# Retention: the squares of the prompt output are taken on ScalarE and summed on VectorE instead of GpSimd

**Profiler page.** One profiled execution on the slowest core, in us unless ns is written; L12 is line 12 of the kernel. 1 busy time (PEld: TensorE's weight loads), 2 busy tenths in 40 slices (PEclk: granted clock), 3 DMA queues, 4 the chain that ended last, 5 costly groups with the idle time before them and its releaser, 6 DMA issues.

```text
span 1472.6 us, 27775 instructions
## 1 busy us (share of the span) xinstructions
PE 1448.3 (98%) x11689; PEld 1421.9 (97%) x11689; DVE 724.9 (49%) x872; ACT 478.9 (33%) x555; POOL 185.2 (13%) x196
## 2 busy tenths in 40 slices
PE   7999999999999999999999999999999999999997
PEld 7989999999999999999999999989999999999997
DVE  5663544444443333476585783885444444442223
ACT  5432333222231221245264362563232222321111
POOL 0011130000000111113014041032210000000221
PEclk9999999999999999999999999999999999999998
DMA  6221122222222222646255273462222222212231
GB/s 240 87 85 71 58 86 86 85 97 103 85 77 79 79 98 97 238 140 225 87 193 171 85 240 125 144 230 86 85 86 86 92 108 85 85 68 86 91 99 59
DMA packets 32382, 165.95 MB, mean 113 GB/s; under 512 B 3920, under 2 KB 6240, under 8 KB 20672
## 3 DMA queue, kind: packets, MB, share of 16 engines
q1 hardware_dynamic: 21936, 126.90, 24.8%
q0 software_dynamic: 10384, 38.16, 7.4%
HBM read 140.46 MB, written 24.59 MB: 112 GB/s over the span
## 4 chain that ended last, share of the span: by engine, by line
PE 96%; DVE 2%; ACT 1%; issue 0%; POOL 0%; DMA 0%; DVEq 0%; SPq 0%; ACTq 0%
PE ps L1399 84%; PE ax L1767 2%; PE ax L1749 1%; PE ax L1776 1%; PE ps L1903 1%; PE ax L1417 1%; PE ps L1494 1%; PE ax L1696 1%; PE ax L1734 0%; PE ax L1574 0%; PE ax L1424 0%; PE ax L1788 0%; PE ax L1399 0%; PE ps L1472 0%; PE ax L1571 0%
## 5 line engine op out<-in xcount | busy, mean ns | idle before, releaser
L1399 PE MATMUL ps<-h_hi,whi 128*128 128x260 f32 x2400 | 488.9, 285 | 0.2 <-DVE eq L755 0.2
L1399 PE MATMUL ps<-h_hi,wlo 128*128 128x260 f32 x2400 | 484.9, 284 | 0.0
L1399 PE MATMUL ps<-h_lo,whi 128*128 128x260 f32 x2400 | 484.1, 283 | 0.0
L1399 PEld LDWEIGHTS ps<-h_hi,whi 128*128 128x128 f32 x2400 | 373.1, 189 | 4.3 <-issue 2.0
L1399 PEld LDWEIGHTS ps<-h_hi,wlo 128*128 128x128 f32 x2400 | 371.3, 189 | 0.0
L1399 PEld LDWEIGHTS ps<-h_lo,whi 128*128 128x128 f32 x2400 | 370.7, 189 | 0.0
L366 ACT ACTIVATE whi<-raw 128x2048 fp32r<-128x2048 f32 (+1 forms) x119 | 210.6, 1770 | 488.9 <-PE ps L1399 481.7
L739 DVE TENSOR_TENSOR wlo<-raw,whi 128x2048 fp32r<-128x2048 f32 (+1 forms) x119 | 254.3, 2137 | 126.7 <-ACT whi L366 126.5
L755 DVE TENSOR_TENSOR t<-ps,rstd 128x520 f32<-128x520 f32 x108 | 75.5, 699 | 273.6 <-PE ps L1399 268.8
L1399 PE MATMUL ps<-hid_hi,whi 128*128 128x260 f32 x660 | 133.2, 283 | 0.0
L1399 PE MATMUL ps<-hid_hi,wlo 128*128 128x260 f32 x660 | 132.7, 282 | 0.0
(11 more groups left out here) (273 smaller groups left out, 1604.0 us busy)
## 6 DMA issues: line engine op xcount, KB each, us to landing
raw<-in_w_f SPq DMA_DIRECT2D x44, 1024.0 KB, 4.8
raw<-in_w_oi SPq DMA_DIRECT2D x24, 1024.0 KB, 4.9
raw<-in_w_d SPq DMA_DIRECT2D x32, 704.0 KB, 4.0
sring<-in_ret_in POOLq DMA_DIRECT2D x32, 512.0 KB, 4.8
out_ret_s<-sring POOLq DMA_DIRECT2D x32, 512.0 KB, 3.2
raw<-in_w_oo SPq DMA_DIRECT2D x8, 1024.0 KB, 4.9
raw<-in_w_e SPq DMA_DIRECT2D x7, 1024.0 KB, 4.9
raw<-in_w_eo SPq DMA_DIRECT2D x4, 1024.0 KB, 4.8
```

Source lines behind the costliest of these rows:

```text
L1399: ins = pe.matmul(dst[t], lhs(a, kw), rhs[b][:, kx, HT * t:HT * t + HT], start=(first and n == 0 and q == 0), stop=(last and n == len(ks_) ...
```

**Timings so far.**

| what | value |
|---|---|
| median of 3 executions | 1471.52 us (1468.33 to 1474.19) |
| profiled execution: its own time, its span | 1474.14 us, 1472.6 us |
| busy over the span: PE, DVE, ACT, POOL | 98%, 49%, 33%, 13% |
| chain that ended last, by engine | PE 96%, DVE 2%, ACT 1% |
| stretch of head 0 (589 to 687 us): PE, DVE, ACT, POOL busy | 97.93, 59.84, 45.09, 20.76 us |
| stretch of head 1 (687 to 785 us): the same | 98.00, 63.90, 44.63, 20.25 us |
| stretch of head 2 (785 to 882 us): the same | 97.00, 63.96, 44.86, 20.91 us |
| PE clock granted in all of them | 1.00 |
| GpSimd's squares L1320, its adds L1323 | 16 of 1071 ns, 12 of 1555 ns |

**Computes.**

```python
def retention_mixer(h, s_ret, pos0, w_in, w_out):
    proj = h @ w_in
    q, k, v, g = jnp.split(proj, [...], axis=-1)
    ...
    o, s_new = gated_linear_recurrence(qh, kh, heads(v, RET_DV), log_a, s_ret)
    o = rms_norm(o).astype(h.dtype)          # y = o * rsqrt(mean(o * o) + EPS), per head and token
    o = o.transpose(0, 2, 1, 3).reshape(B, L, RET_V_WIDTH) * jax.nn.silu(g)
    return o @ w_out, s_new
```

**Modification.** For every head, ScalarE squares block q of `o32` into `tmp[q]` after it has written it, in its own instruction stream: squares 0 and 1 around the copy of block 1, square 2 after the copy of block 3, square 3 after the last decode step. VectorE adds `tmp[1]`, `tmp[2]` and `tmp[3]` to `tmp[0]` (which is `t0`): the first two at the end of the head, the third in the next head after its first tile, or after the last head between two low parts of `o`. GpSimd's squares and adds of the prompt are gone; its small squares of the decode columns stay.

```diff
--- before.py
+++ after.py
@@ -663,19 +663,28 @@
                     act.activation(o32[:, ds(4 * hh + q, 1), 0:NP_].rearrange("p a n -> p (a n)"), ax[q % 2][:],
                                    ACT.Copy).then_inc(r_pvc, 1)
 
+                def square(q):
+                    act.wait_ge(r_pvc, 4 * hh + q + 1)
+                    settled()
+                    act.activation(tmp[q][:, 0:NP_], o32[:, ds(4 * hh + q, 1), 0:NP_].rearrange("p a n -> p (a n)"),
+                                   ACT.Square).then_inc(r_sq if q else r_acc, 1)
+
                 def state(q):
                     act.wait_ge(r_st, 2 * hh + q + 1)
                     act.activation(rst[:, q, :], ax[q][:], ACT.Copy).then_inc(r_stc, 1)
 
                 pv(0)
                 decay(hh, 5)
+                square(0)
                 pv(1)
+                square(1)
                 silu(3)
                 sum_hi(hh, 4)
                 q_first(hh, 5)
                 decay(hh, 6)
                 pv(2)
                 pv(3)
+                square(2)
                 sum_hi(hh, 5)
                 q_first(hh, 6)
                 decay(hh, 7)
@@ -686,6 +695,7 @@
                 if last:
                     out_hi(1)
                 q_first(hh, 7)
+                square(3)
                 state(1)
 
             head(0)
@@ -1041,6 +1051,11 @@
                 dve.wait_ge(r_gd, 4 * hp + q + 1)
                 dve.tensor_tensor(o, o, rs[:], ALU.mult).then_inc(r_on, 1)
 
+            def add_square(hh, q):
+                dve.wait_ge(r_acc, 5 * hh + q)
+                dve.wait_ge(r_sq, 5 * hh + q)
+                dve.tensor_tensor(t0[:, 0:NP_], t0[:, 0:NP_], tmp[q][:, 0:NP_], ALU.add).then_inc(r_acc, 1)
+
             def new_state(hh, b):
                 dve.wait_ge(r_vb, 8 * hh + b + 1)
                 dve.wait_ge(r_g, 8 * hh + b + 1)
@@ -1087,6 +1102,7 @@
                         sum_lo(hh - 1, 7)
                     taken(m0 + t, (M_OI + t) % 2, halves(rv, t))
                     if t == 0 and not first:
+                        add_square(hh - 1, 3)
                         lo(C_OI + 6 * (hh - 1) + 7, 1, W_FULL)
                     if t == 1:
                         chunk(0)
@@ -1201,6 +1217,7 @@
                     lo(C_OO + 1, 1, W_FULL)
                 sequence(5)
                 sequence(6)
+                add_square(hh, 1)
                 if last:
                     out_lo(0)
                     new_state(hh, 7)
@@ -1209,6 +1226,7 @@
                     q_sum(hh, 7)
                 else:
                     sequence(7)
+                add_square(hh, 2)
 
             head(0)
             with dve.Fori(1, HEADS - 1) as hh:
@@ -1219,6 +1237,8 @@
             sum_lo(HEADS - 1, 7)
             for n in range(3, 7):
                 out_lo(n)
+                if n == 4:
+                    add_square(HEADS - 1, 3)
             for q in range(4):
                 finish_gate(HEADS - 1, q)
             out_lo(7)
@@ -1308,20 +1328,6 @@
                 pool.dma_start(sring[:, b % 4, :, :].rearrange("p t n -> p (t n)"),
                                io["ret_in"][ds(4 * b + hh, 1)].rearrange("a p n -> p (a n)")).then_inc(r_in[b % 4], 16)
 
-            def squares_prompt(hh, q):
-
-                src = o32[:, ds(4 * hh + q, 1), 0:NP_].rearrange("p a n -> p (a n)")
-                if q == 0:
-                    pool.wait_ge(r_sg, 4 * hh + 4)
-                else:
-                    pool.wait_ge(r_acc, 5 * hh + q)
-                pool.wait_ge(r_pvc, 4 * hh + q + 1)
-                dst = (t1 if q else t0)[:, 0:NP_]
-                pool.tensor_tensor(dst, src, src, ALU.mult).then_inc(r_sq if q else r_acc, 1)
-                if q:
-                    pool.wait_ge(r_sq, 5 * hh + q)
-                    pool.tensor_tensor(t0[:, 0:NP_], t0[:, 0:NP_], t1[:, 0:NP_], ALU.add).then_inc(r_acc, 1)
-
             def squares_decode(hp):
 
                 pool.wait_ge(r_acc, 5 * hp + 4)
@@ -1353,8 +1359,6 @@
                         pool.wait_ge(r_p, 4 * hh + 4)
                         pool.sem_inc(s_pstep, 1)
                         pool.dma_start(dec[:], io["dec"][ds(hh + 1, 1)].rearrange("a p n -> p (a n)")).then_inc(r_d, 16)
-                    for q in {5: (0, 1), 6: (2,), 7: (3,)}.get(b, ()):
-                        squares_prompt(hh, q)
 
                 pool.wait_ge(r_stc, 2 * hh + 2)
                 pool.sem_inc(s_pstep, 1)
```

**Effect.** Run time stayed within half a per cent, down by 0.27%.

| | before | after |
|---|---|---|
| median of the executions | 1471.3 us (20 executions) | 1467.77 us (20 executions) |
| ratio after / before, 95% interval | | 0.9973 (0.9964 to 0.9982) |
| profiled execution: span | 1472.6 us | 1465.9 us |
| busy over the span: DVE, ACT, POOL | 724.9, 478.9, 185.2 us | 719.8, 485.2, 149.2 us |

The kernel became faster by about 4.0 us by the ratio (2.6 to 5.3 us by the interval); the two medians differ by 3.5 us.

A forecast was written before the change was run, and what follows sets the result against it. TensorE was taken to bound the retention stage; 1.6 us less waiting and 0.5 to 1.5 us more on ScalarE's account made about 0.6 us less, predicted as 1471.0 us, range 1467.0 to 1474.5 us.

The forecast's parts named there:

- TensorE bounds the stage: Retention stage: TensorE is busy practically throughout, 113.13 of 116.00 us in the last head's stretch, so only its idle time can return.
- GpSimd's reads stretch VectorE: End of last head: a low part of o takes 1.80 us beside GpSimd's squares and adds, 0.69 us without, some five times.
- the wait of 1.6 us for a low part of o: Last head: TensorE's wait for VectorE, expected to go as VectorE's chain shortens by some 4 us.
- The last head gives back 1.6 us: Last head: the gain counted in the sum, TensorE's wait for a low part of o, 1.6 us less.
- At most 2.87 us can come back: Last head's stretch: TensorE's idle time, 2.87 us, taken as the most that the change can give back.
- ScalarE's squares cost up to 0.5 us of waiting in each of the first three heads: Before the copy of block 2: 1.16 us added against 0.66 us of slack, up to 1.5 us for three heads.
- The other side: ScalarE's squares also delay decode steps: 2.3 us in each of four heads, 9 us, 1480.7 us; slower by over 0.5%: 0.03.

**Why the range held, and where the sum was off.**

The cause of the gain: in the last head GpSimd's squares and adds read SBUF while VectorE's instructions with two SBUF inputs ran, and stretched those from about 0.7 us to between 1.6 and 2.0 us. VectorE there makes the low parts of the split fp32 values for which TensorE waits, 1.61 us at the longest; that wait is gone after the change. With the squares on ScalarE the piece from the last head's first transpose of `v` to the mean over its squares fell from 79.87 to 76.93 us. With the new scheme in the last head alone it was 76.95 us, in the other three heads alone 79.85 us. With GpSimd's arithmetic put back in the last head, its result read by nobody, it was 81.07 us; with memsets of similar length in its place, which only write, 76.93 us. The kernel became faster by 0.27% (0.18% to 0.36%), 1467.77 against 1471.3 us.

The range of 1467.0 to 1474.5 us held by its width, with 0.8 us to spare at its lower end, and not by its sum: 0.6 us of gain was forecast and called too small to measure, and 3.5 us came, which 20 executions of each kernel did show. The mechanism of the gain was right; its size and the cost set against it were not, and both errors went the same way.

Point by point:

- **TensorE bounds the stage, so the change can give back only its waits.** Right in kind: VectorE and GpSimd lost 5.1 and 36.0 us of busy time and the kernel 4 us.
- **GpSimd's reads stretch VectorE, and without them the wait of 1.6 us for a low part of o goes.** Right. The wait is gone, and the two runs with work put on GpSimd show the mechanism. From the first stretched instruction to the end of the low part for which TensorE waits, VectorE took 13.96 us before (972.00 to 985.96 us) and 10.33 after (967.93 to 978.26 us): 3.6 us less, where some 4 us was forecast: six instructions were stretched (some five in the forecast), and two adds of 0.68 us came in. The 1.80 us and 0.69 us that the forecast set side by side belong to two different low parts, not to the same one, but the first of them did take 0.70 us after the change. The Trainium skill says in "SBUF — State Buffer", section "Who interferes with whom", that a VectorE instruction with two SBUF inputs contends with a GpSimd instruction that reads SBUF and not with one that only writes it. This case's traces agree: an instruction with two SBUF inputs that takes 0.75 us alone took 1.96 us beside squares and stayed 0.75 us beside memsets. VectorE's update of the decode state, with one input in PSUM, took 1.40 to 1.41 us for two instructions with squares beside it and without.
- **The last head gives back 1.6 us.** Mis-sized: it gave back 2.94 us. Each pause of TensorE costs more than its idle row says. Across the wait of 1.61 us the pairs of matmuls on either side start 2.02 us apart, where 0.24 us is usual, and the next pair comes 0.34 us later instead of 0.24: 1.88 us lost.

```profile
983.99 0.40 PE L1399 MATMUL ps<-o_hi,wlo 128*128 128x260 f32 x2
986.01 0.51 PE L1399 MATMUL ps<-o_hi,whi 128*128 128x260 f32 x2 [1.61 <-DVE o_lo L1068]
986.35 0.41 PE L1399 MATMUL ps<-o_lo,whi 128*128 128x260 f32 x2
```

Two further short pauses, which the forecast put at nothing, cost about 0.55 and 0.51 us: one has an idle row of 0.27 us, the other has none, but its matmuls start 0.51 us apart instead of 0.24. Both stand ahead of a decode output and are gone after the change. 1.88 + 0.55 + 0.51 = 2.94 us.
- **At most 2.87 us can come back, TensorE's idle time in the last head.** This bound fell: 2.94 us came back in the last head although 0.90 us of idle time is left there, and 3.5 us in the stage. Part of a pause is booked as busy time. The row of a pair lasts 0.40 us while pairs start 0.24 us apart, so rows overlap by 0.16 us when nothing is waited for, and the idle row of a pause does not count the overlap that is lost; after the pause the next pair comes another 0.10 us late. The same 555 matmuls were busy 77.00 us before and 76.03 after. The Trainium skill says in "TensorE: Matmul & The Clock Gate", section "Step-by-step: what each phase is for", that the drain of one matmul overlaps the fill of the next when they follow each other closely. By that rule a pause loses the overlap once, and the rows agree in direction: the long pause lost 0.27 us beyond its idle time.
- **ScalarE's squares cost up to 0.5 us of waiting in each of the first three heads, 0.5 to 1.5 us in sum.** Wrong: no wait for ScalarE appeared there, and those heads became 0.56 us shorter for another reason, given below. The forecast set 1.16 us of squares against 0.66 us between the end of ScalarE's copy of block 2 of `prob @ v` and TensorE's next use of its PSUM bank, but did not look for idle time of ScalarE ahead of that copy. In head 1 there was some, in the kernel before:

```profile
772.23 0.60 ACT L663 ACTIVATE o<-ax 128x512 f32 x1 [0.22 <-PE ax L1767]
...
774.25 0.72 ACT L570 ACTIVATE acc<-sring,qs 128x512 f32<-128x512 f32 x1 [0.38 <-DVE sring L1049]
```

After the change there is at most 0.12 us between these instructions, and in the stream a square takes 0.52 us from start to start, not 0.62:

```profile
773.44 0.62 ACT L669 ACTIVATE t<-o 128x512 f32 x1
773.96 0.62 ACT L575 ACTIVATE th<-acc 128x512 fp32r<-128x512 f32 x1
```

Two squares of 0.52 us less 0.60 us of idle time leave the copy 0.44 us later, inside the 0.66 us of slack: it ends at 773.06 us, and TensorE takes the bank at 773.28. That little more would have fitted in is shown by the run with each square done twice, and the second waiting for the first: 1474.38 us, 5.2 us more in the first three heads.

- **The other side, in which ScalarE's work also holds up the decode steps.** Not here, but it is real: with the squares doubled, TensorE waits 3.0 us for the decode step's low part and 1.5 us for the copies.

With the two sizes as measured, 2.94 + 0.56 us, the sum is 3.5 us where the forecast had 0.6.

The 0.56 us of the first three heads was a term that the forecast did not have: 0.37 us of it lies in head 0, 0.19 us in head 1 and nothing in head 2, all at the decode outputs. The largest part, in head 0 of the kernel before (GpSimd's add, VectorE's low part of the decode output, TensorE's matmuls), then the low part after:

```profile
680.40 1.30 POOL L1323 TENSOR_TENSOR t<-t,t 128x512 f32<-128x512 f32 x1
680.89 1.37 DVE L1063 TENSOR_TENSOR tl<-acc,th 128x512 fp32r<-128x512 f32 x1
681.89 0.40 PE L1776 MATMUL ax<-vtok_lo,ktok_hi 128*128 128x512 f32 x1
682.31 0.50 PE L1696 MATMUL ax<-th,osel 128*128 128x512 f32 x1
```
```profile
677.38 0.68 DVE L1078 TENSOR_TENSOR tl<-acc,th 128x512 fp32r<-128x512 f32 x1
```

The stretched low part ends at 682.26 us and TensorE goes on at 682.31, 0.42 us after the matmul ahead where 0.23 is usual. So it is the same stretching. That is read from the rows; no run put GpSimd's reading back in these heads with all else as changed.

**What to carry to other kernels.**

Where TensorE is busy nearly always, look for the few waits that it has, and at the instruction that ends them: if that is a VectorE instruction with both inputs in SBUF, look at what GpSimd reads beside it, since work that no one waits for can still be on the path. Count the pauses as well as their length: here each cost about 0.25 us or more beyond its idle time. Before charging added work to an engine, subtract the idle time that the engine has ahead of the instruction that matters, and double the added work once on the chip to see how near the edge it is, without a wait between the two halves.

**What the runs showed of the hardware that was not expected.**

- A difference of 3 us in a kernel of 1470 us is under the scatter of single executions (1468.33 to 1474.81 us before, 1463.07 to 1471.74 after), but pieces cut at the same matmuls at a granted clock of 1.00 repeat to 0.02 us: 76.93, 76.95 and 76.93 us in three different kernels.
- GpSimd loses less than VectorE: fifteen of its sixteen squares took 1.04 to 1.05 us, the one beside the stretched instruction at 972.00 us like the one at 678.15 us with VectorE idle. But the square at 973.48 us, which starts while that instruction still runs, took 1.38 us, and the twelve adds took 1.29 to 1.73 us.
- GpSimd need not start first: VectorE's instruction at 972.00 us was stretched to 1.96 us by a square whose row starts at 972.35 us. With a memset that starts 0.32 us after the same instruction it took 0.75 us. The profile's times on GpSimd are rough.
